# Norm vectors waited for where they are used, loads of the sample group issued earlier, and GpSimd adding up the convolution's pages and squares before TensorE sums over them

## The chip, the cores and the metric

The kernel runs on all 8 cores of one Trainium2 chip. Each core works on its own share of the batch, with no exchange between cores, and the time is that of the slowest core in microseconds of device time. The profile is one execution, taken on the slowest core.

## The reference

One layer of a hybrid decoder, for a prompt group (8 sequences of 2048 tokens, one per core) and a sample group (128 sequences of 8 new tokens, 16 per core, with stored states). D_MODEL is 1024, the branches are 512 wide.

```python
h = rmsnorm(x, norm_pre_mix);  z = h @ w_in          # ca, cb, hq, hf, hi, hgate, mq, gates
u = ca * sigmoid(cb)
c = causal_dwconv([state_conv | u], conv_w) + conv_b  # width 31, 512 channels
c = silu(layernorm(c, conv_ln_g, conv_ln_b));  p_conv = c @ w_conv_out
o = hgrn2_chunkwise(q, k, v, logf, state)             # 4 heads, 128x128 state
p_hg = (rmsnorm(o) * silu(hgate)) @ w_hg_out
p_mem = softmax(qm @ mem_k) @ mem_v @ w_mem_out       # 256 memory tokens
m = (g0 * p_conv + g1 * p_hg + g2 * p_mem) @ w_out
x = x + rmsnorm(m, norm_post_mix)
x = x + rmsnorm(swiglu(rmsnorm(x, norm_pre_ffn)), norm_post_ffn)
```

The layer norm of `c` runs over the 512 channels, which lie on partitions in four blocks of 128 (pages j = 0 to 3). Its mean and mean square are therefore sums over partitions.

## The kernel before

A core has 17 tiles of 128 tokens: four prompt groups p0 to p3 of four tiles, and the sample group s of one tile. The text also calls them G0 to G3 and G4. There are three stages, and each goes over the groups in this order: (1) projections, the three branches, with results stored to DRAM as `hT_d` and `br_d`; (2) gates, output projections of the branches and `w_out`; (3) the FFN. Every engine runs a hand-written program, in order, and waits on counters of the others. Weights of stages 2 and 3 are converted to bf16 in DRAM by GpSimd's DMAs (`to_bf16`), 36 pieces spread over stages 1 and 2.

**Stage 1, a prompt group.** `stage_proj` projects f and q (per head), then runs the column sums of the group before (`ln_sums`), then v, cb/ca (per j), mq and hgt. `stage_tiles` then runs four tiles: recurrence, attention, and parts of the convolution; J = 0 (pages 0 and 1) ends in the second tile, J = 1 (pages 2 and 3) in the fourth. ScalarE writes the convolution's pages `LF(G, j)` in fp32 (`conv_out_`, L1027). GpSimd squares them (`squares`, L1707, addition L1712) into `LK`. One group later TensorE multiplies a matrix of ones by the pages and by the squares; helper `mm`, L477, makes the matmuls here and nearly everywhere:

```python
mm(bank(4)[:, 0:G.W], [(ones32[:], LF(G, j)) for j in range(4)])
mm(bank(5)[:, 0:G.W], [(ones32[:], LK(G, j)) for j in range(3 if G.kind == "p" else 4)])
```

One fp32 matmul of these shows as two passes in the trace, so a prompt group has 7 x 2 = 14. VectorE makes mean and variance of the sums (`ln_center`, L1306 to L1312) between `decay(2)` and `decay(3)` of the next group's `stage_proj`; ScalarE takes the root (`ln_root`, L948), VectorE the reciprocal (L1316) and the product (L1322), ScalarE the silu (L942, `cT_ready`). In `stage_proj` four PSUM banks go round; `gated(j)` (VectorE, L1351 or L1353) frees the bank of `ca` j. The order of VectorE there is decay 0, 1, 2, center, decay 3, gated 0, reciprocal, gated 1, scale, gated 2, gated 3, windows (L1362 to L1373). A decay is a scan (L1337), a small copy (L1340), a product (L1342) and a reciprocal (L1343); GpSimd then multiplies (L1675).

On ScalarE the copy of mq (L1006) of a group waits until the third branch store of the group before has landed (`br_out[2]`). GpSimd in `stage_tiles` takes, per tile: root of the next group's tile (L1625, L1627), `o_root` (L1697, L1699), in the second and fourth tile `squares`, then one or two `to_bf16`. VectorE's `norm_h` (L1263) waits for the root.

**Stage 1, the sample group.** The convolution needs the stored inputs: SyncE loads `sconvT` (L1829) after everything of the prompt groups, and ScalarE copies it to `ubs` (L1108) at the head of `stage_sample`. TensorE waits for that copy and runs the convolution (L605). ScalarE then takes the pages, root, `keys(0)` (L1120), `state_bf(0)` and `(1)` (L1127), silu, and waits for the stores of o_ncs. GpSimd waits for the convolution and for p3's convolution branch in DRAM, loads keys and values (`keys_in`, L1730, `values_in`, L1733), and multiplies the states by their decays (L1756). VectorE adds to them (L1521). SyncE issues, in this order: states 0 to 3, o_nhp, states 4 to 7 (L1832), p3's branch store (L1802), 16 small o_ncs stores (L1854), `slice_in(0)` to `(3)` between pairs of state stores (L1836), `load2(G0)` (hT2 L1877, br2 L1880), slices 4 and 5, the sample's branch stores, slices 6 and 7 (L1839), `load2(G1)`, `wo2` (L1896), `gain(gPost)`, `gain(gFfn)`, `gain(gA)` (L1770, each waits until it has landed, L1771), then x2 tiles.

**Stage 2.** For each group, d = 0 to 7 and three branches: 8 gate matmuls and 4 projection matmuls; d needs slice d. ScalarE makes the tanh (L1203), VectorE product and sum (L1567, L1570, L1576). Tiles of the group before go through `w_out_tile`, `post` (L1544, L1547) and `pre_ffn` (L1553) in between. At the head of VectorE's stage 2 stand two waits, outside any function:

```python
dve.wait_ge(*gain_in.at(1))
dve.wait_ge(*gain_in.at(2))
```

## Time and profile before

| what | value |
|---|---|
| median of 2 runs | 1482.23 us (1478.54 to 1485.92) |
| profiled execution | 1477.3 us |
| its span on the slowest core (3) | 1475.7 us |
| spans of the eight cores | 1460.7 to 1475.7 us |
| mean granted TensorE clock, core 3 | 0.943 |
| TensorE, VectorE, ScalarE, GpSimd busy | 86%, 45%, 35%, 15% |
| stage 1, prompt groups | about 38 to 462 us |
| sample group | about 462 to 582 us |
| stage 2 begins, runs on | 588.9, 622.95 us |

A busy share is an average over the span. The 40 slices of the page show where an engine is idle, the table of stretches puts numbers on that, the chain of waits names what the end of the work hung on, and the timelines show the single waits. Idle time of an engine other than the one that sets the pace costs nothing.

### The profile page before, as it was taken

What the parts mean: (1) busy time and instruction counts of PE and PEld (TensorE: products, weight loads), DVE (VectorE), ACT (ScalarE), POOL (GpSimd) and SP (SyncE); (2) the same over time, 40 slices, a digit from 0 to 9 for tenths busy, and PEclk for the clock granted to TensorE, in tenths of its full rate; (3) what the DMA queues carried; (4) which work ended last, traced back from release to release, by engine and by line L of the source; (5) the groups of instructions that cost most, each with busy time, mean ns of one, the idle gap of its engine ahead of it and who ended that gap; (6) DMA issues with size and microseconds to landing.
All of it is one profiled execution on the core that took longest, in us unless ns stands there. A gap on an engine that the chain in (4) does not pass through costs nothing.

```text
span 1475.7 us, 23515 instructions; the slowest of 8 cores (1460.7 to 1475.7 us)
## 1 busy us (share of the span) xinstructions
PE 1271.6 (86%) x8260; PEld 639.7 (43%) x8260; DVE 657.4 (45%) x1017; ACT 511.4 (35%) x1087; POOL 218.6 (15%) x353
## 2 busy tenths in 40 slices
PE   1797988988988445399998999789999999999997
PEld 0344434444445333144443444544444444444445
DVE  5626857867956254044554555441121121122122
ACT  3338647568466263022332333331111111111111
POOL 6403223223232041000110110110000000000000
PEclk9899999999998665599999999999999999999998
DMA  9975955947829989701648231499020030030020
GB/s 198 184 134 84 147 99 103 169 102 103 156 53 123 218 290 318 275 27 16 184 103 211 58 104 57 132 282 336 10 98 8 1 122 21 1 114 30 0 93 30
DMA packets 47519, 176.98 MB, mean 120 GB/s; under 512 B 12251, under 2 KB 13275, under 8 KB 37405
## 3 DMA queue, kind: packets, MB, share of 16 engines
q0 software_dynamic: 11520, 55.06, 24.8%
q1 hardware_dynamic: 35885, 120.42, 24.4%
q8 instruction: 70, 1.15, 0.3%
q14 instruction: 44, 0.36, 0.1%
HBM read 182.86 MB, written 77.20 MB: 176 GB/s over the span
## 4 chain that ended last, share of the span: by engine, by line
PE 71%; DMA 9%; DVE 7%; issue 5%; ACT 4%; POOL 1%; another core or an unknown queue 1%; SPq 0%; DVEq 0%; ACTq 0%; POOLq 0%
PE Q L477 56%; PE Q L873 11%; DMA arena<-sconvT 3%; DMA arena<-gains 2%; PE Q L603 1%; DMA arena<-w1q 1%; DMA h_d<-arena 1%; ACT arena L1058 1%; DVE stat L1443 1%; DVE arena L1434 1%; DMA br_d<-arena 1%; ACT arena L900 1%; DMA x_d<-arena 1%; DVE arena L1263 1%; DVE arena L1455 1%
## 5 line engine op out<-in xcount | busy, mean ns | idle before, releaser
L477 PE MATMUL Q<-arena 128*128 128x512 bf16 (+3 forms) x5096 | 942.0, 346 | 106.5 <-DVE arena L1567 31.6
L477 PEld LDWEIGHTS Q<-arena 128*128 128x128 bf16 x5096 | 461.0, 101 | 583.5 <-issue 146.0
L1614 DVE TENSOR_TENSOR arena<-arena,Q 128x512 bf16<-128x512 f32 (+1 forms) x110 | 66.6, 607 | 265.1 <-PE Q L477 263.1
L873 PE MATMUL Q<-arena 128*128 128x512 bf16 x748 | 162.3, 379 | 0.0
L1245 ACT ACTIVATE arena<-Q 128x512 f32<-128x512 f32 (+1 forms) x110 | 58.6, 533 | 282.0 <-PE Q L477 278.8
L1625 POOL TENSOR_SCALAR stat<-stat 128x1 f32<-128x1 f32 x70 | 18.7, 267 | 867.2 <-ACT arena L900 866.2
L1203 ACT ACTIVATE arena<-Q 128x512 f32<-128x512 f32 (+1 forms) x120 | 63.3, 533 | 206.3 <-PE Q L477 186.4
L1567 DVE SCALAR_TENSOR_TENSOR arena<-arena,Q 128x512 f32<-128x512 f32 (+1 forms) x120 | 70.8, 604 | 123.4 <-PE Q L477 66.1
L873 PEld LDWEIGHTS Q<-arena 128*128 128x128 bf16 x748 | 73.1, 98 | 88.1
L900 ACT ACTIVATE arena<-Q 128x1024 bf16<-128x1024 f32 x34 | 34.8, 1024 | 158.6 <-PE Q L873 118.9
L1596 DVE SCALAR_TENSOR_TENSOR arena<-Q,stat,gA 128x1024 f32<-128x1024 f32 x17 | 21.8, 1282 | 111.4 <-POOL stat L1627 111.4
L603 PE MATMUL Q<-arena 64*64 64x512 bf16 x992 | 65.6, 406 | 0.5 <-issue 0.4
L1343 DVE RECIPROCAL arena<-arena 128x512 f32<-128x512 f32 (+1 forms) x20 | 57.3, 2863 | 0.0
L1544 DVE SCALAR_TENSOR_TENSOR arena<-Q,stat,arena 128x1024 f32<-128x1024 f32 x17 | 21.8, 1282 | 63.0 <-POOL stat L1627 63.0
L1443 DVE TENSOR_REDUCE stat<-Q 128x2 f32<-128x512 f32 x32 | 22.0, 688 | 55.4 <-PE Q L641 55.4
L1675 POOL TENSOR_TENSOR arena<-arena 128x512 f32<-128x512 f32 (+1 forms) x20 | 28.7, 1437 | 112.1 <-DVE arena L1343 112.1
L1627 POOL TENSOR_TENSOR stat<-stat,powc 128x1 f32<-128x1 f32 x70 | 42.5, 608 | 10.4
L900 ACT ACTIVATE arena<-arena 128x1024 bf16<-128x1024 f32 x36 | 38.2, 1060 | 11.1 <-DVE arena L1547 6.3
L603 PEld LDWEIGHTS Q<-arena 64*64 64x64 bf16 x992 | 28.4, 113 | 26.3 <-issue 10.4
L1693 POOL TENSOR_TENSOR arena<-arena,hgb 128x512 f32<-128x512 f32 x17 | 21.5, 1266 | 107.4 <-ACT arena L1022 107.4
L1058 ACT ACTIVATE arena<-Q,stat 128x256 f32<-128x256 f32 x64 | 30.1, 480 | 13.7 <-DVE stat L1445 13.6
L486 PE MATMUL Q<-identb,arena 128*128 128x128 bf16 x152 | 13.6, 242 | 19.5 <-DVE arena L1263 19.5
(169 smaller groups left out, 1073.8 us busy)
## 6 DMA issues: line engine op xcount, KB each, us to landing
b_late<-w_late POOLq DMA_DIRECT2D x27, 1024.0 KB, 16.8
arena<-x_all SPq DMA_DIRECT2D x34, 512.0 KB, 5.0
arena<-b_late SPq DMA_DIRECT2D x10, 1024.0 KB, 15.7
arena<-b_late SPq DMA_DIRECT2D x8, 1152.0 KB, 15.2
x_d<-arena SPq DMA_DIRECT2D x17, 512.0 KB, 7.0
arena<-x_d SPq DMA_DIRECT2D x17, 512.0 KB, 3.3
y<-arena SPq DMA_DIRECT2D x17, 512.0 KB, 2.6
arena<-b_late SPq DMA_DIRECT2D x13, 512.0 KB, 18.6
```

Of the source, the lines that this page charges most:

```text
L477: ins = pe.matmul(out, lhsT=a, rhs=b, start=(start and i == 0), stop=(stop and i == n - 1))
L603: ins = pe.matmul(bank(bs[i])[cols, :], lhsT=diag[j][rows, k, :], rhs=UB[rows, j, k:k + 512], start=(k == 0), stop=(k == 30))
L873: ins = pe.matmul(bank(b), lhsT=act3(j)[:, 128 * tt:128 * tt + 128], rhs=wfd[:, j, 512 * hf:512 * hf + 512], start=(j == 0), stop=(j == 21))
L900: act.activation(out=junk, in_=src, func=AF.Square, accum_out=nst(nst_of[n])[0]).then_inc(*ss_ready.up(n))
L1058: ins = act.activation(out=thp(u % 2)[:, 256 * e:256 * e + 256], in_=bank(7)[:, 256 * e:256 * e + 256], func=AF.Exp, bias=mx[:, e:e + 1], ...
L1203: act.activation(out=th2(n % 4)[:, 0:G.W], in_=bank(n % 2)[:, 0:G.W], func=AF.Tanh, scale=0.5).then_inc(*th_ready.up(G.name, "g", n))
L1245: act.activation(out=sg3(j % 2)[:, 0:G.W], in_=bank(2 * (j % 2))[:, 0:G.W], func=AF.Silu).then_inc(*sg_ready.up(G.name, j))
L1343: dve.reciprocal(Fp(G, h), P).then_inc(*own(G.name, "rP", h))
L1443: dve.tensor_reduce(out=mx, in_=bank(7).rearrange("p (h m) -> p h m", h=2), axis=AX.X, op=ALU.max).then_inc(*own(G.name, "max", u))
L1567: dve.scalar_tensor_tensor(A if br == 0 else t_, t_, 1.0, pr, op0=ALU.add, op1=ALU.mult).then_inc(*own(G.name, "gp", n))
L1614: dve.tensor_tensor(act3(j)[:, 0:G.W], sg3(j % 2)[:, 0:G.W], bank(2 * (j % 2) + 1)[:, 0:G.W], op=ALU.mult).then_inc(*act_ready.up(G.name, j))
L1627: pool.tensor_tensor(b, a, powc[:, 0:1], op=ALU.pow).then_inc(*rstd_ready.up(n))
```

## The change

Three groups of edits.

1. Norm vectors: VectorE's two waits for the gains move into `post(0)` and `pre_ffn(0)`.
2. Early loads and order: sconvT is loaded in the store loop of p3, and its copy by ScalarE is in the sample's `stage_proj`. On SyncE p3's branch store and the o_ncs stores go ahead of states 4 to 7, a wait for that branch store goes, and `load2(G0)` goes ahead of `slice_in(2)`. On ScalarE the sample's root comes after `keys(0)` and the first states, and the wait for the o_ncs stores before the first exponentials.
3. Column sums: for a prompt group GpSimd adds the four pages to one and the four squares to one. TensorE sums over one page each, 4 passes for 14, and waits for GpSimd ahead of both. GpSimd has one operation more at J = 0 and four more at J = 1. The sample group keeps its sums.

The diff, shortened:

```diff
             def ln_sums(G):
                 pe.wait_ge(*conv_evac.at(G.name, 3))
-                take(4)
-                mm(bank(4)[:, 0:G.W], [(ones32[:], LF(G, j)) for j in range(4)])
-                take(5)
                 if G.kind == "p":
                     pe.wait_ge(*csq_ready.at(G.name))
-                mm(bank(5)[:, 0:G.W], [(ones32[:], LK(G, j)) for j in range(3 if G.kind == "p" else 4)]).then_inc(*sums_done.up(G.name))
+                take(4)
+                mm(bank(4)[:, 0:G.W], [(ones32[:], v) for v in ([LK(G, 1)] if G.kind == "p" else [LF(G, j) for j in range(4)])])
+                take(5)
+                mm(bank(5)[:, 0:G.W], [(ones32[:], v) for v in ([LK(G, 0)] if G.kind == "p" else [LK(G, j) for j in range(4)])]).then_inc(*sums_done.up(G.name))
...
+                if G.kind == "s":
+                    act.wait_ge(*sconv_in.at(0))
+                    act.activation(out=ubs[:, :, :, 0:30], in_=sconvf.rearrange("p j (s r) -> p j s r", s=16), func=AF.Copy, scale=2.0
+                                   ).then_inc(*conv_evac.up("sconv"))
                 for j in range(4):
                     act.wait_ge(*proj_done.at(G.name, "cb", j))
...
-                ln_root(G)
                 act.wait_ge(*tr_done.at("k", "s", 0))
                 keys(0)
                 state_bf(0)
                 state_bf(1)
+                ln_root(G)
                 for j in range(4):
                     ln_silu(G, j)
-                act.wait_ge(*conv_out.at("all"))
...
             def post(ti):
                 dve.wait_ge(*rstd_ready.at(("w", ti)))
+                if ti == 0:
+                    dve.wait_ge(*gain_in.at(1))
...
-            dve.wait_ge(*gain_in.at(1))
-            dve.wait_ge(*gain_in.at(2))
...
                 if J == 0:
+                    if G.gi:
+                        pool.wait_ge(*br_out[0].at(G.gi - 1))
+                    for c in range(2):
+                        pool.wait_ge(*conv_evac.at(G.name, c))
+                        step(pool.tensor_tensor(LK(G, c), LF(G, c), LF(G, c), op=ALU.mult), "sq", c)
                     pool.wait_ge(*pool_step.at(G.name, "sq", 1))
-                    pool.tensor_tensor(LK(G, 0), LK(G, 0), LK(G, 1), op=ALU.add).then_inc(*pool_step.up(G.name, "sq", 2))
-                    pool.wait_ge(*pool_step.at(G.name, "sq", 2))
+                    step(pool.tensor_tensor(LK(G, 0), LK(G, 0), LK(G, 1), op=ALU.add), "ss", 1)
+                    pool.wait_ge(*pool_step.at(G.name, "ss", 1))
+                    step(pool.tensor_tensor(LK(G, 1), LF(G, 0), LF(G, 1), op=ALU.add), "sum", 1)
                 else:
-                    ins.then_inc(*csq_ready.up(G.name))
+                    for c in (2, 3):
+                        pool.wait_ge(*conv_evac.at(G.name, c))
+                        step(pool.tensor_tensor(LK(G, 2), LF(G, c), LF(G, c), op=ALU.mult), "sq", c)
+                        pool.wait_ge(*pool_step.at(G.name, "sq", c))
+                        step(pool.tensor_tensor(LK(G, 0), LK(G, 0), LK(G, 2), op=ALU.add), "ss", c)
+                        pool.wait_ge(*pool_step.at(G.name, "ss", c))
+                    step(pool.tensor_tensor(LK(G, 2), LF(G, 2), LF(G, 3), op=ALU.add), "sum", 2)
+                    pool.wait_ge(*pool_step.at(G.name, "sum", 2))
+                    pool.tensor_tensor(LK(G, 1), LK(G, 1), LK(G, 2), op=ALU.add).then_inc(*csq_ready.up(G.name))
...
                 store_hT(GROUPS[G.gi + 1])
+                if G.gi == 3:
+                    sp.wait_ge(*h_ready.at(16))
+                    sp.dma_start(out=sconvf, in_=sconvT).then_inc(*sconv_in.up(0))
...
-            for b in range(4, 8):
-                state_in(b)
             sp.wait_ge(*cT_ready.at("p3", 3))
             store_br(0, GROUPS[3], cTp)
-            sp.wait_ge(*br_out[0].at(3))
             sp.wait_ge(*dve_step.at("s", "ut"))
             for s_ in range(16):
                 sp.dma_start(out=o_ncs[s_, 22:30, :], in_=thp(0)[8 * s_:8 * s_ + 8, :]).then_inc(*conv_out.up("all" if s_ == 15 else s_))
+            for b in range(4, 8):
+                state_in(b)
...
             state_store(3)
+            sp.wait_ge(*conv_evac.at("sconv"))
+            load2(GROUPS[0])
             slice_in(2)
```

## Rows read from the trace of the kernel before

**Rows 1.** Page: engine list; granted TensorE clock in 40 slices, tenths.

```profile
...
PE 1271.6 (86%) x8260; PEld 639.7 (43%) x8260; DVE 657.4 (45%) x1017; ACT 511.4 (35%) x1087; POOL 218.6 (15%) x353
...
PEclk9899999999998665599999999999999999999998
...
```

**Rows 2.** Stretches: length, busy us of PE, PEld, DVE, ACT, POOL; clock, DMA share, GB/s.

```profile
...
550.00:583.00 33.00, 17.53 (x264) 14.10 (x264) 18.04 (x43) 13.10 (x44) 6.16 (x6) 0.60 1.01 321
583.00:623.00 40.00, 9.68 (x33) 3.75 (x34) 0.89 (x2) 2.37 (x5) 0.00 (x0) 0.59 0.86 296
...
```

**Rows 3.** Chain of waits, 460 to 620: start us, us, what.

```profile
...
463.34 37.23 DMA arena<-sconvT
...
595.98 21.67 DMA arena<-gains
...
```

**Rows 4.** Timeline, TensorE, 480 to 640: start, us, line, what, idle before.

```profile
...
484.65 9.35 PE L477 MATMUL Q<-arena 128*128 128x128 bf16 x64 [1.71 <-DVE arena L1353]
503.18 2.45 PE L605 MATMUL Q<-arena 64*64 64x128 bf16 x82 [9.18 <-ACT arena L1108]
...
515.94 1.28 PE L605 MATMUL Q<-arena 64*64 64x128 bf16 x40 [2.23 <-issue]
...
581.82 0.58 PE L628 MATMUL Q<-identb,arena 128*128 128x128 bf16 x4 [1.60 <-DVE arena L1434]
588.89 9.63 PE L477 MATMUL Q<-arena 128*128 128x512 bf16 x32 [6.48 <-DMA arena<-br_d]
622.95 17.22 PE L477 MATMUL Q<-arena 128*128 128x512 bf16 x67 [24.43 <-DVE arena L1567]
...
```

**Rows 5.** Timeline, TensorE, projection of group p1 and column sums of p0.

```profile
...
167.77 6.17 PE L477 MATMUL Q<-arena,ones 128*128 128x512 f32 x14
173.78 16.57 PE L477 MATMUL Q<-arena 128*128 128x512 bf16 x76
...
```

**Rows 6.** Timeline, SyncE's DMA issues, sample group and after.

```profile
...
477.78 29.88 SPq L1832 DMA_DIRECT2D arena<-shg  x4
...
584.97 7.93 SPq L1839 DMA_DIRECT2D arena<-b_late  x2
...
```

**Rows 7.** Timeline, ScalarE, sample group.

```profile
...
500.65 1.81 ACT L1108 ACTIVATE arena<-arena 128x1920 bf16<-128x1920 f32 x1 [5.31 <-DMA arena<-sconvT]
...
527.68 2.00 ACT L1127 CAST arena<-arena 128x1024 bf16<-128x1024 f32 x2
...
```

**Rows 8.** Timeline, VectorE, three stretches (p0's tiles, p1's and the sample's projection).

```profile
...
139.25 1.28 DVE L1263 SCALAR_TENSOR_TENSOR arena<-arena,stat,gA 128x1024 bf16<-128x1024 f32 x1
...
158.25 1.22 DVE L1337 TENSOR_TENSOR_SCAN arena<-startp,arena 128x512 f32<-128x512 f32 x1 [2.98 <-ACT arena L973]
159.58 0.18 DVE L1340 COPY decs<-arena 128x16 f32<-128x16 f32 x1
...
171.33 0.99 DVE L1340 COPY decs<-arena 128x16 f32<-128x16 f32 x1
...
190.36 0.63 DVE L1351 SCALAR_TENSOR_TENSOR arena<-arena,Q 128x512 bf16<-128x512 f32 x1
...
474.57 0.69 DVE L1306 TENSOR_SCALAR arena<-Q 128x512 f32<-128x512 f32 x1 [3.72 <-PE Q L477]
...
```

**Rows 9.** Timeline, GpSimd: squares, root, key multiplication, first keys of the sample.

```profile
...
134.72 1.28 POOL L1712 TENSOR_TENSOR arena<-arena 128x512 f32<-128x512 f32 x1
...
138.14 0.56 POOL L1627 TENSOR_TENSOR stat<-stat,powc 128x1 f32<-128x1 f32 x1
...
152.18 1.04 POOL L1707 TENSOR_TENSOR arena<-arena 128x512 f32<-128x512 f32 x1 [2.50 <-ACT arena L1027]
...
170.29 1.99 POOL L1675 TENSOR_TENSOR arena<-arena 128x512 f32<-128x512 f32 x1 [4.04 <-DVE arena L1343]
...
520.14 0.60 POOL L1730 DMA_DIRECT2D arena<-b_kt  x1 [23.40 <-DMA br_d<-arena]
...
```

**Rows 10.** Waits in the projection of p1: for whom, us, times, longest.

```profile
...
ACT arena L1006 <- DMA br_d<-arena: 10.9, 1, 10.9
...
```

More of the change, by code:

```diff
@@ L1839, in slice_in, with load2 @@
                 sp.dma_start(out=rb(w2off(d), 4608), in_=b_late[:, O_SLICE + 4608 * d:O_SLICE + 4608 * d + 4608]).then_inc(*w2_in[d].up(0))
+            def load2(G):
+                if G.gi >= 2:
+                    sp.wait_ge(*proj_done.at(GROUPS[G.gi - 2].name, "p", 23))
+                sp.wait_ge(*hT_out.at(G.gi))
+                sp.dma_start(out=hT2(G), in_=hT_d[G.gi, :, :, 0:G.W]).then_inc(*hT2_in[G.gi % 2].up(G.gi))
+                for b in range(3):
+                    sp.wait_ge(*br_out[b].at(G.gi))
+                    sp.dma_start(out=br2(G, b), in_=br_d[b, G.gi, :, :, 0:G.W]).then_inc(*br2_in[G.gi % 2].up(G.gi, b))
             sp.wait_ge(*sums_done.at("p3"))
@@ L1870, in sync_program @@
             state_store(7)
-            def load2(G):
-                if G.gi >= 2:
-                    sp.wait_ge(*proj_done.at(GROUPS[G.gi - 2].name, "p", 23))
-                sp.wait_ge(*hT_out.at(G.gi))
-                sp.dma_start(out=hT2(G), in_=hT_d[G.gi, :, :, 0:G.W]).then_inc(*hT2_in[G.gi % 2].up(G.gi))
-                for b in range(3):
-                    sp.wait_ge(*br_out[b].at(G.gi))
-                    sp.dma_start(out=br2(G, b), in_=br_d[b, G.gi, :, :, 0:G.W]).then_inc(*br2_in[G.gi % 2].up(G.gi, b))
-            sp.wait_ge(*conv_evac.at("sconv"))
-            load2(GROUPS[0])
             slice_in(4)
```

18 lines of the change are left out of this document (6 added, 12 removed).

## The prediction

> **What bounds the kernel now.** I read the page first: its engine list, then its slices. TensorE is busy for 86% of the span and no other engine for half of it, so time is won only where TensorE stands still or where its own work shrinks. The 40 slices of 37 us show where it stands still: in the 14th to the 17th the granted clock falls from nine tenths to five and six [rows 1]. That is the sample group of the first stage and the passage to the second stage. The table by stretches puts numbers to it: TensorE is busy 17.5 of 33 us, then 9.7 of 40 [rows 2]. The same rows show the DMA engines 86 to 101% busy there at 296 to 321 GB/s, so whether a transfer can come earlier matters too.
>
> Next the chain of waits, for what stands in those holes. There are two transfers: sconvT, 37 us, and the first of two gains, 21.7 us [rows 3]. TensorE's own timeline tells what each costs. It waits 9.2 us for ScalarE's copy of sconvT before the sample convolution. After the sample group's last transposes (581.8, over at 582.4) it waits 6.5 us for the first tiles of the second stage, runs 32 matmuls in 9.6 us, then waits 24.4 us for VectorE [rows 4], and VectorE at that time stands before its two gain waits at the head of the stage. The gains are used only in `post` and `pre_ffn` of tile 0, a whole group later.
>
> The rest of the kernel is dense. In the projection of each later group, TensorE runs the column sums in fp32: 14 passes in 6.0 us, since the next matmuls start at 173.78 [rows 5].
>
> **The change part by part.**
>
> *Gain waits moved into tile 0, loads of group 0 earlier.* Before, work of the second stage resumes for good at 622.95 with 9.6 us already done: as if it had begun at 613.3 without a hole. After, hT2 and br2 of group 0 are issued after the fourth state store instead of after the eighth, over 20 us earlier, so they are there when the sample group ends. Were that end still 582.4, the gain would be 613.3 - 582.4 = 30.9 us. What is late next? Per d the second stage takes 3 x 12 matmuls; at the 0.218 us of one matmul in a dense stretch (76 in 16.57 us, [rows 5]) that is 7.9 us, 63 us for group 0. Slice 6 is needed 47 us after the start, group 1's tiles at 63, `wo2` about 70, the gains at about 75. Before, all of these were in when the work resumed at 622.95, 40.5 us after the end of the sample group. Slice 6 is issued 2.6 us after that end and slice 7 within 10.5 [rows 6]; even with the 37 us that sconvT took [rows 3] they are there at 40 and 48, before 47 and 55. So nothing takes the place of the wait. The clock has to climb back once instead of twice: 32 matmuls in 9.63 us and 67 in 17.22 are 2.7 us each above 0.218. I take 1 us for it, bounds 0 and 2.7.
>
> *sconvT earlier.* It is issued behind the store of the last hT, in the tile stage of p3, some 30 us before its old 463.3 [rows 3]. With its old 37 us it is in by about 470, and ScalarE wants it only after p3's column sums, which were over at 474.5 [rows 8]: about covered. The copy itself (1.8 us, [rows 7]) moves from behind the projection to ahead of the first `cb` tanh, where ScalarE is what TensorE waits for. There the shorter column sums of p3 help: 10 of 14 passes go, 4.3 us, and VectorE has waited 3.7 us for them [rows 8]. So the tanh comes 3.7 - 1.8 = 1.9, say 2 us earlier, and the projection ends at 492.0 instead of 494.0 (484.65 + 9.35, [rows 4]). The convolution then starts at 492 instead of 503.2: 11.2 us.
>
> *Order of ScalarE in the sample group.* Keys and the first states go ahead of the root. Before, the state copies start at 527.7 [rows 7], 10.5 us after the convolution's last matmul; GpSimd's decays and VectorE's first state sums hang on them. After, they start at some 4.5 us after it, and VectorE is next held by its own layer norm, which ends where it did: about 2.5 us gained, bounds 0 and 3.5. The wait for the sample's o_ncs stores moves behind other work and is worth nothing beside that.
>
> *Keys, values and states.* GpSimd issues the first keys at 520.1, when p3's branch store has landed [rows 9], 2.9 us after the convolution ends at 517.2 [rows 4]. That store stood behind four state loads whose issue took 29.9 us [rows 6]. After, it goes ahead of them and lands before the convolution ends at about 506, so the keys move with it. The states 4 to 7 are issued behind 16 small stores, and ScalarE takes them only after the first keys are used. Sum for the sample group: 11.2 + 2.5 = 13.7 us. But 2.5 MB for group 0 now run beside keys and values on engines that are full [rows 2]; at 300 GB/s that is 8 us of transfer. Some of it may reach keys or values with little slack, so I take 12 us; bounds 0 and 16 (13.7 and the last gap inside the convolution, 2.2 us, [rows 4]).
>
> The Trainium skill, DMA: Bandwidth & Descriptors, section Queues, rings and completion order, says that each DMA engine serves the queues it has work for in turn, packet by packet. By that rule GpSimd's keys keep their share against whatever SyncE has queued, and the 13.7 would stand; the shares in the stretches can't show which queue gets them.
>
> *Column sums.* TensorE's work falls by 10 x 0.43 = 4.3 us per prompt group, 17.2 in all, but not all of it is on the path. In the projections of G1 to G3 VectorE is close behind: `gated(1)` ends at 191.0 [rows 8], and TensorE needs its bank for the last `ca`, which started 88 matmuls after 173.78, at about 193.0 [rows 5]. So it can come forward by 2.0 us. In G1 even that is lost, because ScalarE waits 10.9 us for p0's third branch store [rows 10], whatever TensorE does. In G3 the VectorE chain of windows sets the end, for about 0.8. Gain: 0 + 2.0 + 0.8 = 2.8 us (p3's is counted above).
>
> *GpSimd's additions.* A square takes 1.04 us, an addition 1.28 [rows 9]. J = 1 goes from two squares to two squares and four additions with waits between: 2 x 1.17 + 4 x 1.43 = 8.1 us (some 0.14 of wait behind each), from 152.2 to 160.3. TensorE wants the result at 167.8 [rows 5]: 7.5 us of cover. For p3 the f and q matmuls ahead of the sums are 64 of 128 columns instead of 512, so some 7 us of the cover are gone; 0 to 1 us is left, and an overrun there costs what it is long. The two weight conversions issued behind it come 5 us later; what they convert is read only a stage later. J = 0 gains one addition, 1.4 us less a wait of 0.5 that goes; behind it stands the root of the third next tile, over at 138.7, and VectorE takes it at 139.25 with 0.5 us to spare [rows 8, 9]. So 0.5 to 0.9 us later, three times: 2 us lost.
>
> The price that no row shows is what the new operations do to VectorE. The rows nearest: a copy of 128x16 takes 0.99 us instead of 0.18 when a GpSimd multiplication runs, and that multiplication 1.99 where an addition takes 1.28 [rows 8, 9]. J = 1's additions fall into a stretch where VectorE waits for ScalarE, so I take 0.3 us per group, 1 in all. From below it is nothing. From above: each of the 20 new operations stops VectorE for 2.0 us, 40 us.
>
> The Trainium skill, SBUF — State Buffer, section SBUF: two separate sides, calls the port pair of VectorE and GpSimd an exclusive lock, held for the full instruction while the other blocks. The 0.99 us copy agrees. By that rule the upper end is the right one wherever VectorE holds the path; my 1 us rests on its idle time there.
>
> **The sum** against the profiled execution, 1477.3 us with a span of 1475.7: 30.9 + 1 + 12 + 2.8 - 2 - 1 = 43.7, so 1433.6. The median of the runs before is 1482.2, 4.9 higher, one run at 1478.5; I add 1 for that: 1434.
>
> **The rivals.**
> - *The sample group gives nothing* (0.20). The loads pulled ahead collide on full DMA engines [rows 2] and keys or values come later by what the convolution won; the gain at the passage remains. 1434 + 12 = 1446. For it: in these stretches every byte competes. Against: sconvT's megabyte leaves this stretch for an emptier one.
> - *A second wait behind the first* (0.07). The start of the second stage depends on slices or `wo2` after all, for 10 to 20 us of the 31: 1444 to 1454.
> - *More than forecast* (0.09). The 13.7 us are had in full, the clock comes back without a loss, G1's store lands 2 us sooner and GpSimd's additions cost nothing: 1434 - 4 - 1.7 - 2 - 3 = 1423.
> - *No faster, or slower* (0.03). GpSimd's 20 operations hold VectorE. This eats the 48 us from 2.4 us per operation on, and makes the kernel 2% slower (30 us more) from 3.9 us. At 2.0 each, with all on the path, 1434 + 39 = 1473. Against: VectorE idles 3.0 us beside the J = 1 chain, and nothing in the trace holds it for over a microsecond. The lock of the page above is this mechanism.
> - *The forecast* (0.61): 1424 to 1444.
>
> The range reaches from 1422, most of the better case, to 1449, the whole first rival. A measurement here tells about 2% from no change; 2% below 1482 is 1452.6. The forecast, the first rival, the better case and most of the second lie under it: faster 0.94, within 2% 0.05, slower 0.01.
>
> **What would show it.** Profile after: no gain transfer in the chain near 600; TensorE idle under 2 us between the sample group's last transposes and the second stage; those transposes at 568 to 572; the sample convolution starting near 492 with no wait for L1108's copy; 4 fp32 passes in 1.7 us per prompt group, and no TensorE wait on GpSimd but at most 1 us at p3; the G1 wait for br_d longer by about 2 us; keys issued by 508. I am wrong if waits on kt_in or vs_in appear in the sample group, if slices 4 to 7 stop TensorE in group 0, or if VectorE's decay operations in the projections stretch by over a microsecond.

## The result, and the profile after

| | before | after |
|---|---|---|
| median of the compared runs | 1481.07 us | 1438.42 us |
| ratio to before, 95% interval | | 0.9712 [0.9684, 0.9739] |
| profiled execution, and its span | 1477.3, 1475.7 us | 1437.2, 1435.6 us |
| TensorE busy | 1271.6 us | 1248.0 us |
| first w_out transposes, which follow group 0 of the second stage | 707.56 us | 671.17 us |

The change makes the kernel 2.9% faster, some 43 us by the medians, 40.1 between the two profiled executions; both were core 3. 1434 was forecast, with 1422 to 1449 as range. Every ratio here and below compares executions in which both halves of the chip ran at their usual clock. The page after, its engine list and granted clock, answers to [rows 1]. The slow slices are three where there were four, with sevens and fives instead of sixes and fives:

```profile
PE 1248.0 (87%) x8220; PEld 626.6 (44%) x8220; DVE 660.5 (46%) x1017; ACT 512.1 (36%) x1087; POOL 248.8 (17%) x373
...
PEclk9899989999999755899999999899999999999999
```

TensorE's timeline of the changed kernel, from the sample group's projection into the second stage (start us, us, line, what, idle time before and what ended it), answers to [rows 4]:

```profile
479.91 9.87 PE L477 MATMUL Q<-arena 128*128 128x128 bf16 x64 [1.16 <-DVE arena L1355]
489.70 2.28 PE L605 MATMUL Q<-arena 64*64 64x128 bf16 x122
497.69 3.97 PE L605 MATMUL Q<-arena 64*64 64x128 bf16 x126 [5.71 <-issue]
...
524.60 4.66 PE L477 MATMUL Q<-arena 128*32 128x256 bf16 x32 [3.16 <-DMA arena<-b_kt]
...
538.89 3.57 PE L477 MATMUL Q<-arena 128*32 128x256 bf16 x16 [6.65 <-DMA arena<-b_kt]
...
557.77 3.57 PE L477 MATMUL Q<-arena 128*32 128x256 bf16 x16 [3.76 <-DMA arena<-b_kt]
...
580.53 0.59 PE L628 MATMUL Q<-identb,arena 128*128 128x128 bf16 x4 [1.59 <-DVE arena L1436]
580.97 90.36 PE L477 MATMUL Q<-arena 128*128 128x512 bf16 x412
671.17 0.61 PE L831 MATMUL Q<-identb,arena 128*128 128x128 bf16 x8
```

Three things are to be seen. The passage to the second stage is closed: 412 matmuls follow the transposes with no wait among them, where 6.5 and 24.4 us were lost. The wait of 9.2 us before the sample convolution is gone too, and it starts at 489.70 instead of 503.18. But the sample group ends only 1.3 us earlier, and three waits for cached keys (`b_kt`), 13.6 us in all, are in it that [rows 4] did not have. The chain of waits of the changed kernel, 490 to 557, names what set that end (start us, us, what):

```profile
490.70 21.23 DMA br_d<-arena
...
512.55 0.60 POOL arena L1745
...
522.22 18.09 DMA o_nhs<-arena
...
540.83 0.49 POOL arena L1748
541.40 15.91 DMA arena<-b_kt
```

55 of these 67 us are three transfers in a row: p3's branch store, then a store of finished states, for which GpSimd waits before its next values and keys, then those keys. In the kernel before, the store at that place took 6.8 us, not 18.1 (its chain):

```profile
532.33 6.79 DMA o_nhs<-arena
```

What SyncE had issued beside it in the changed kernel (its timeline): states 4 to 7 just ahead of it, group 0's loads 11 to 15 us behind it.

```profile
491.12 18.94 SPq L1876 DMA_DIRECT2D o_ncs<-arena  x16
510.11 2.03 SPq L1848 DMA_DIRECT2D arena<-shg  x4
...
520.58 1.97 SPq L1852 DMA_DIRECT2D o_nhs<-arena  x2
...
533.51 0.45 SPq L1861 DMA_DIRECT2D arena<-hT_d  x1
534.05 1.58 SPq L1864 DMA_DIRECT2D arena<-br_d  x3
```

The prompt's column sums read in its waits and timelines. GpSimd beside p0's tiles, `o_root` (its reciprocal root) behind J = 0 and then the chain of J = 1, answers to [rows 9]:

```profile
139.41 2.22 POOL L1703 TENSOR_TENSOR stat<-stat,powc 128x4 f32<-128x4 f32 x1
...
152.74 1.04 POOL L1724 TENSOR_TENSOR arena<-arena 128x512 f32<-128x512 f32 x1 [2.71 <-ACT arena L1031]
153.92 1.26 POOL L1726 TENSOR_TENSOR arena<-arena 128x512 f32<-128x512 f32 x1
...
159.44 2.00 POOL L1730 TENSOR_TENSOR arena<-arena 128x512 f32<-128x512 f32 x1
```

TensorE and VectorE in p1's projection, where p0's sums are taken, answer to [rows 5, 8]. TensorE's last wait there in the kernel before, then the changed kernel:

```profile
205.86 10.00 PE L477 MATMUL Q<-arena 128*128 128x512 bf16 x32 [4.28 <-ACT arena L1006]
```

```profile
168.33 1.88 PE L477 MATMUL Q<-arena,ones 128*128 128x512 f32 x4
...
182.93 19.11 PE L477 MATMUL Q<-arena 128*128 128x512 bf16 x80 [2.37 <-ACT arena L982]
207.22 3.14 PE L477 MATMUL Q<-arena 128*128 128x512 bf16 x7 [5.17 <-ACT arena L1010]
```

```profile
158.81 1.57 DVE L1339 TENSOR_TENSOR_SCAN arena<-startp,arena 128x512 f32<-128x512 f32 x1 [3.24 <-ACT arena L973]
160.48 0.99 DVE L1342 COPY decs<-arena 128x16 f32<-128x16 f32 x1
```

The sums are 4 passes in 1.9 us where they were 14 in 6.2. Behind them TensorE gives most of the saved 4.3 us back to ScalarE's evacuations: 2.4 us where it had not waited, and 5.2 us where it had waited 4.3. GpSimd's chain is over at 161.4, 6.9 us before TensorE wants it; meanwhile VectorE's scan takes 1.57 us instead of 1.22 and its small copy 0.99 instead of 0.18.

**Where the 40.1 us came from.** I took the same event in both timelines and kept the differences:

| up to | before | after | earlier by |
|---|---|---|---|
| first matmul | 38.48 | 37.42 | 1.1 |
| end of p3's tiles | 461.8 | 459.05 | 2.8 |
| sample group's last transposes | 581.82 | 580.53 | 1.3 |
| second stage, as if begun without a hole | 613.3 | 580.97 | 32.3 |
| first w_out transposes | 707.56 | 671.17 | 36.4 |
| end of the span | 1475.7 | 1435.6 | 40.1 |

So the prompt stage gave 1.7 of its own, the sample group lost 1.5, the passage gave 31.0, the clock behind it 4.1, and everything behind group 0 of the second stage 3.7. In that last part TensorE's waits for VectorE's product (L1571, before L1567) and for ScalarE's tanh (L1205, before L1203) are 13.0 us, before 16.6; one wait of 3.66 us for the tanh, at 798 in the kernel before, is gone.

### The profile page after: what moved, and what is told of

Its sections match the earlier page's. It is cut to its first block, busy times and chain, and to the rows that moved or that the text cites. A ratio compares the mean times of both kernels' runs of the same rounds, so it can differ in the third digit from the quotient of the medians.

```text
span 1435.6 us, 23474 instructions; the slowest of 8 cores (1422.1 to 1435.6 us)
## 1 busy us (share of the span) xinstructions
PE 1248.0 (87%) x8220; PEld 626.6 (44%) x8220; DVE 660.5 (46%) x1017; ACT 512.1 (36%) x1087; POOL 248.8 (17%) x373
## 4 chain that ended last, share of the span: by engine, by line
PE 66%; DVE 10%; DMA 7%; issue 7%; ACT 5%; POOL 3%; another core or an unknown queue 1%; DVEq 0%; SPq 0%; ACTq 0%; POOLq 0%
PE Q L477 52%; PE Q L873 11%; DVE arena L1345 2%; PE Q L603 1%; DMA br_d<-arena 1%; DMA o_nhs<-arena 1%; DMA arena<-w1q 1%; DMA h_d<-arena 1%; DMA arena<-b_kt 1%; DVE arena L1339 1%; ACT arena L1062 1%; ACT arena L900 1%; DMA arena<-x_all 1%; DVE arena L1436 1%
## 5 line engine op out<-in xcount | busy, mean ns | idle before, releaser
L477 PE MATMUL Q<-arena 128*128 128x512 bf16 (+3 forms) x5096 | 942.6, 346 | 98.5 <-DMA arena<-b_kt 13.6
L1629 POOL TENSOR_SCALAR stat<-stat 128x1 f32<-128x1 f32 x70 | 19.1, 272 | 822.0 <-ACT arena L900 821.0
L1205 ACT ACTIVATE arena<-Q 128x512 f32<-128x512 f32 (+1 forms) x120 | 63.3, 533 | 168.3 <-PE Q L477 152.4
L1571 DVE SCALAR_TENSOR_TENSOR arena<-arena,Q 128x512 f32<-128x512 f32 (+1 forms) x120 | 70.9, 604 | 90.0 <-PE Q L477 69.4
L603 PE MATMUL Q<-arena 64*64 64x512 bf16 x992 | 59.9, 378 | 0.6 <-issue 0.4
L1559 DVE SCALAR_TENSOR_TENSOR arena<-arena,stat 128x1024 bf16<-128x1024 f32 x17 | 21.8, 1284 | 18.5 <-POOL stat L1631 18.5
```

The lines of the kernel that those rows point to most:

```text
L477: ins = pe.matmul(out, lhsT=a, rhs=b, start=(start and i == 0), stop=(stop and i == n - 1))
L603: ins = pe.matmul(bank(bs[i])[cols, :], lhsT=diag[j][rows, k, :], rhs=UB[rows, j, k:k + 512], start=(k == 0), stop=(k == 30))
L1205: act.activation(out=th2(n % 4)[:, 0:G.W], in_=bank(n % 2)[:, 0:G.W], func=AF.Tanh, scale=0.5).then_inc(*th_ready.up(G.name, "g", n))
L1571: dve.scalar_tensor_tensor(A if br == 0 else t_, t_, 1.0, pr, op0=ALU.add, op1=ALU.mult).then_inc(*own(G.name, "gp", n))
```

## The experiments

Every ratio is to the kernel before, on the same chip. The changed kernel's two measurements (0.9712, and 0.9758 in the repeat) come from two sets of runs. The repeat ran beside the states-first, store-first and deferred kernels. For the others a comparison with the changed kernel goes over two ratios, each on its own chip, and is as wide as their intervals.

**1. The gain waits alone.** The kernel before; the diff moves the two waits and nothing else.

```diff
@@ post(ti)
                 dve.wait_ge(*rstd_ready.at(("w", ti)))
+                if ti == 0:
+                    dve.wait_ge(*gain_in.at(1))
@@ pre_ffn(ti)
                 dve.wait_ge(*rstd_ready.at(("x", ti)))
+                if ti == 0:
+                    dve.wait_ge(*gain_in.at(2))
@@ head of VectorE's second stage
-            dve.wait_ge(*gain_in.at(1))
-            dve.wait_ge(*gain_in.at(2))
```

> The kernel before with one edit: the two gain waits stand in tile 0 of post and pre_ffn. Theory A (the gain waits held nearly all that was won): TensorE starts the second stage at 588.9 as before, the 24.4 us wait and the second climb of the clock go, and the wait at the h2 store two groups later shrinks; 24.4 + 2.7 + up to 5 = 27 to 32 us less than the kernel before, so a ratio near 0.980. The 6.5 us wait for br2 stays. Theory B (the early loads of group 0 are what lets the second stage run on): slices or tiles of group 1 stop TensorE inside the second stage once it no longer waits for the gains, and less than 15 us are won, a ratio above 0.990.

Measured: 0.9854 [0.9829, 0.9878], 21.6 us less, some 5 us under the 27 to 32 that theory A had named. TensorE's timeline of this kernel:

```profile
585.36 0.58 PE L628 MATMUL Q<-identb,arena 128*128 128x128 bf16 x4 [1.60 <-DVE arena L1434]
591.74 88.53 PE L477 MATMUL Q<-arena 128*128 128x512 bf16 x403 [5.79 <-DMA arena<-br_d]
```

The wait for VectorE is gone and the wait for `br_d` stands, as theory A has it, and nothing stops TensorE inside group 0, against theory B. These two moved waits are half of the change's gain. From the start of the second stage to the w_out transposes it takes 90.3 us, the changed kernel 90.2, the kernel before 118.7. Without the hole of 24.4 that is 94.2. So the hole cost 4.0 us beyond its own length, in matmuls run while the granted clock was still below 1. Taken in the same way over all eight cores, group 0 takes 93.5 us in the kernel before, 90.8 in the changed one and 90.8 with the gain waits alone: 2.7 us in the mean.

**2. The column sums alone, and everything but them.** The first kernel is the one before with the changed `ln_sums` and `squares`; the second is the changed one with these two functions as before.

```diff
@@ ln_sums(G), the first kernel; the second has it the other way round
-                mm(bank(4)[:, 0:G.W], [(ones32[:], LF(G, j)) for j in range(4)])
+                mm(bank(4)[:, 0:G.W], [(ones32[:], v) for v in ([LK(G, 1)] if G.kind == "p" else [LF(G, j) for j in range(4)])])
```

> The kernel before with the column sums of the change alone: 4 passes for 14 on TensorE, 20 more GpSimd operations. Theory A (by the terms of the prediction): 2 us in p2's projection, 0.8 in p3's, up to 3 in the sample's, less 2 for roots that come late and 1 for VectorE: 0 to 5 us less, ratio 0.997 to 1.000. Theory B (TensorE's 17 us count in full): ratio 0.988. Theory C (GpSimd's operations hold VectorE): slower by 5 us or more, ratio above 1.003.

> The changed kernel with the column sums of before. Theory A: the waits and the loads make the difference, so it is 0 to 5 us slower than the changed kernel, some 37 to 43 us faster than before, ratio 0.971 to 0.975. Theory B (the sums carry a good part, and with the sample's projection ending earlier they count more): ratio 0.980 or above.

Measured: 1.0002 [0.9969, 1.0034] and 0.9766 [0.9741, 0.9792]; the changed kernel has 0.9712 and, the second time, 0.9758 [0.9713, 0.9803]. Alone the sums are worth nothing to within 5 us either way. That is the edge of theory A; B (0.988) and C (slower by 5 us or more) lie outside. Within the changed kernel they are worth between 1 and 8 us by the two ratios' middles, which is no more than the spread between the changed kernel's two measurements, and the repeat's interval holds nothing too. The second result lies between its two theories. Alone, 17 us less work on TensorE bring nowhere near 17.

**3. Group 0's loads late.** The changed kernel with the loads behind the eighth state store, as before. If these 2.5 MB disturb keys and values, the sample group gets shorter.

```diff
-            sp.wait_ge(*conv_evac.at("sconv"))
-            load2(GROUPS[0])
             slice_in(2)
...
             state_store(7)
+            sp.wait_ge(*conv_evac.at("sconv"))
+            load2(GROUPS[0])
```

> The changed kernel with group 0's hT2 and br2 loaded after the eighth state store, as before. In the changed kernel the sample group's keys land late (TensorE waits 13.6 us for them) and its last transposes come only 1.3 us earlier than before though its convolution begins 13.5 us earlier. Theory A (those 13.6 us come from the convolution branch's store and the state loads ahead of it, not from group 0's loads): the sample group ends within 3 us of 581, and TensorE waits some 6 us for br2 at the start of the second stage: 3 to 8 us slower than the changed kernel. Theory B (group 0's 2.5 MB crowd out the keys, the first rival of the prediction): the sample group ends 8 us or more earlier, about 573, and the kernel is as fast as the changed one or faster.

Measured: 0.9791 [0.9767, 0.9816]. The wait for `br_d`, 5.2 us, is back at 588.09, and one of three waits for keys is gone (7.2 us instead of 13.6). The group does not end 8 us earlier, as theory B would have it, but at 582.3. Against the changed kernel's two ratios late is worse by 0.3 to 0.8%, 5 to 12 us; the interval of the repeat holds no difference too. So early loads probably pay, and not beyond doubt. They lengthen the way from keys to end by 0.8 to 1.6 us (see the means over eight cores below) and spare the wait of 5.2.

**4. sconvT late.** The changed kernel, with load and copy of sconvT where they were.

```diff
@@ ScalarE, stage_proj
-                if G.kind == "s":
-                    act.wait_ge(*sconv_in.at(0))
-                    act.activation(out=ubs[:, :, :, 0:30], ...
@@ ScalarE, stage_sample: the same three lines at its head
@@ SyncE: sconvT's load behind the last branch stores of p3
```

> The changed kernel with sconvT loaded after everything of p3 and copied at the head of stage_sample, as before. Theory A (from keys on the sample group is bound by the bytes of the DMA engines, 313 to 333 GB/s in every variant): the convolution begins 10 to 13 us later, near 502, the keys 5 to 8 us later, and the kernel is 3 to 8 us slower than the changed one. Theory B (my prediction's term: a microsecond of convolution is a microsecond of time): 10 to 13 us slower.

Measured: 0.9770 [0.9727, 0.9813]. The convolution waits 12.8 us for the copy and starts at 502.50; yet the kernel is 0.6% slower than the changed one by its first measurement, and 0.1% by its repeat. Of the 13 us by which the convolution comes earlier, 2 to 9 reach the end by these ratios, and their intervals hold none too. Theory B, 10 to 13 us, is not borne out.

**5. The order of the transfers.** First the changed kernel once more, unaltered; then states 4 to 7 ahead of p3's branch store; then the opposite, with states 2 and 3 and the o_nhp store behind it, and the second keys issued ahead of the first values; then slices 1 to 5 behind the last state store.

```diff
@@ states first
+            for b in range(4, 8):
+                state_in(b)
             sp.wait_ge(*cT_ready.at("p3", 3))
             store_br(0, GROUPS[3], cTp)
@@ store first
-            for b in range(4):
+            for b in range(2):
                 state_in(b)
...
             store_br(0, GROUPS[3], cTp)
+            for b in range(2, 4):
+                state_in(b)
@@ slices late
-            slice_in(1)
-            slice_in(2)
-            slice_in(3)
-            slice_in(4)
-            slice_in(5)
+            for d in range(1, 6):
+                slice_in(d)
```

> The changed kernel unaltered, for a comparison on the same chip with the three that follow. All theories: a ratio to the kernel before near 0.971, convolution of the sample group at about 489, its last transposes near 581, keys issued near 512.

> The changed kernel with states 4 to 7 issued ahead of p3's convolution branch store, as before the change. Theory A (in the sample group everything after the convolution waits for keys, and the keys wait for that store to land, 21 us after its issue, behind what SyncE issued ahead of it): two more megabytes ahead of the store make it land and the keys start 5 us or more later, and the kernel is 3 to 8 us slower than the changed one. Theory B (the DMA engines are simply full and the order of the same bytes is a wash): within 2 us of the changed one.

> The changed kernel with states 2 and 3 and o_nhp issued behind p3's convolution branch store, and the second keys ahead of the first values on GpSimd's queue. Theory A (the store's place in SyncE's queue decides): it has one megabyte ahead of it instead of two and a quarter, keys are issued 4 to 8 us earlier, the second keys land 9 us earlier against their issue, 4 to 9 us faster than the changed kernel. Theory B (full engines, order a wash): within 2 us.

> The changed kernel with the weight slices 1 to 5 (5.8 MB) behind the last state store of the sample group; slice 0 stays. They are needed 7.9 us apart once the second stage runs. Theory A (bytes bound the sample group from 510 on): 4 to 5 MB fewer at 325 GB/s are 12 to 15 us of transfer, the waits for keys (7.6 to 13.6 us) go, 6 to 12 us faster than the changed kernel, with a wait of 0 to 4 us for slice 1. Theory B (what bounds is the chain of keys, buffers and state stores, each waiting for the one before): under 3 us.

The unaltered kernel had its keys at 507.8 and its last transposes at 571.6, where 512 and 581 were expected. Measured: 0.9758 [0.9713, 0.9803], 0.9730 [0.9684, 0.9777], 0.9723 [0.9679, 0.9766] and 0.9707 [0.9672, 0.9742]. None can be told from another, so the 3 to 8 us slower and 4 to 9 us faster of the first two theories A are not seen; the late slices' theory A, 6 to 12 us, stays open between the two measurements of the changed kernel. With the states first the keys go out at 517.70 instead of 507.79, and the group ends only 4 us later (575.7 for 571.6). With the store first, three waits for keys of 7.6 us in all become one of 11.7. Order moved the wait to another transfer and gave no time that these runs can show.

**6. Fewer bytes.** The last three tiles of p3 and the sample's projection each issue conversions of FFN weights on GpSimd, six in all, which are needed only in the third stage. They move into the second stage by themselves, since its tiles convert what is left. The second kernel adds the late slices of experiment 5.

```diff
-                to_bf16(1)
+                if G.kind == "p":
+                    to_bf16(1)
@@ after each tile
-                        to_bf16(2 if tt % 2 else 1)
+                        if not (G.gi == 3 and tt >= 1):
+                            to_bf16(2 if tt % 2 else 1)
```

> The changed kernel with six weight conversions of the FFN (6 MB written, 12 read) moved out of p3's last three tiles and the sample's projection into the second stage, where TensorE is dense and the DMA engines are mostly idle. Theory A (bandwidth in the sample group is the bound there): p3's branch store lands within 10 us of its issue, keys are issued when the convolution ends, about 506, TensorE's waits for keys fall from 13.6 us to under 5: 6 to 12 us faster than the changed kernel. Theory B (the queue of SyncE itself, its states and small stores, is the bound): the conversions run on GpSimd's own queue and taking them away gives under 3 us.

> The same with six FFN weight conversions moved into the second stage as well. Theory A: what the conversions gave (about 10 us, from the convolution's fetch gaps and keys issued at its end) adds to the slices: 12 to 20 us faster than the changed kernel, ratio to the kernel before 0.958 to 0.963. Theory B (both free the same wait): no more than the better of the two, ratio near 0.968.

Measured: 0.9690 [0.9651, 0.9729] and 0.9676 [0.9641, 0.9710]. The first is 0.7% under the changed kernel run beside it (10 us; the intervals overlap by a little), the second 0.8% under it, and 0.4% under its first measurement. The late slices alone, on the chip of the second kernel, have 0.9707, so there the conversions add 0.3%, within the intervals. The 12 to 20 us of that kernel's theory A did not come. The DMA view of 440 to 510, packets, MB and share of the 16 engines per queue; first the changed kernel:

```profile
DMA packets 2388, 10.27 MB, mean 147 GB/s; under 512 B 225, under 2 KB 723, under 8 KB 1613
...
q0 software_dynamic: 864, 6.29, 75.1%
q1 hardware_dynamic: 1517, 3.88, 18.8%
...
br_d<-arena SPq DMA_DIRECT2D x3, 512.0 KB, 21.2
```

The same view of the kernel without the six conversions:

```profile
q1 hardware_dynamic: 2124, 5.42, 23.9%
...
q0 software_dynamic: 12, 0.10, 0.4%
...
br_d<-arena SPq DMA_DIRECT2D x3, 512.0 KB, 3.6
```

The conversions were 75% of the load: 0.751 x 70 / 6.29 = 8.4 us of all 16 engines per MB written, where the plain transfers take 0.188 x 70 / 3.88 = 3.4. The MB are those of the bf16 result; the fp32 source is twice as long, so per MB read it is 4.2. Without them a branch store lands 3.6 us after its issue, not 21.2, on all eight cores 2.7 to 3.8 us against 18.8 to 23.4 (11.8 to 17.2 in the kernel before). This and the keys, issued as the convolution ends, are as theory A had them; the waits for keys, 6.7 us, did not fall under 5. The convolution itself loses less too (TensorE's timeline, against 5.71 and 4.50 us in the changed kernel; the keys no longer wait for the store):

```profile
496.15 2.28 PE L605 MATMUL Q<-arena 64*64 64x128 bf16 x122
500.02 0.24 PE L605 MATMUL Q<-arena 64*64 64x128 bf16 x2 [1.60 <-issue]
500.47 3.05 PE L605 MATMUL Q<-arena 64*64 64x128 bf16 x124 [0.20 <-issue]
505.20 0.58 PE L724 MATMUL Q<-identb,arena 128*128 128x128 bf16 x4 [1.68 <-issue]
```

**7. p0's store freed as well.** The last kernel, with the two conversions behind p0's last tile moved too, and two per tile in the second stage's first five tiles. It asks whether the wait for `br_d` in p1's projection is made by conversions, as the late keys were.

```diff
-                        if not (G.gi == 3 and tt >= 1):
+                        if not (G.gi == 3 and tt >= 1 or G.gi == 0 and tt == 3):
@@ second stage
-                to_bf16(1)
+                to_bf16(2 if ti < 5 else 1)
```

> The same with the two conversions behind p0's last tile moved to the second stage too, where its first five tiles take two each. They stand beside p0's branch stores, for which ScalarE waits 11.8 us and TensorE 5.2 us in p1's projection. Theory A (those stores share the engines with the conversions; the wait hides what shorter column sums give there): the wait goes, 5 to 10 us more than the run before it. Theory B (the stores wait for the hT store ahead of them in SyncE's queue): under 2 us more.

Measured: 0.9917 [0.9880, 0.9954], 2.5% slower than the kernel it is made from. The stretches of this kernel (length, busy us of PE, PEld, DVE, ACT, POOL; clock, DMA share, GB/s) show a gain and a larger loss; ahead of them the first stretch in the kernel it is made from:

```profile
153.00:205.00 52.00, 44.08 (x200) 19.48 (x200) 45.10 (x41) 22.07 (x34) 16.00 (x19) 0.99 0.99 146
```

```profile
153.00:205.00 52.00, 49.62 (x221) 22.03 (x219) 44.98 (x40) 29.01 (x46) 16.04 (x19) 0.97 0.55 115
...
660.00:700.00 40.00, 40.00 (x199) 18.64 (x198) 21.81 (x27) 13.69 (x23) 7.02 (x15) 1.00 0.96 135
700.00:740.00 40.00, 3.51 (x17) 1.37 (x14) 0.54 (x2) 1.19 (x2) 0.00 (x0) 0.59 0.91 144
```

In p1's projection the engines of the DMA are 55% busy instead of 99%, ScalarE's wait for `br_d` is gone, and TensorE is busy 49.6 of 52 us where the kernel it is made from has 44.1. Its second stage begins at 562.16 against 569.26. So theory A holds for the wait. Then TensorE stands for 38 us (its timeline, and below it SyncE's, which says why):

```profile
741.74 3.43 PE L477 MATMUL Q<-arena 128*128 128x512 bf16 x8 [38.23 <-DVE arena L1571]
```

```profile
661.05 0.33 SPq L1863 DMA_DIRECT2D arena<-hT_d  x1
661.49 2.97 SPq L1866 DMA_DIRECT2D arena<-br_d  x3
664.56 0.49 SPq L1926 DMA_DIRECT2D x_d<-arena  x1
735.24 0.33 SPq L1919 DMA_DIRECT2D arena<-x_all  x1
```

The store of x_d stands behind 2.5 MB of loads for a later group, while two conversions at a time fill the engines at 135 to 144 GB/s. Its landing frees the buffer for the next x_all load, which is issued 70 us later. VectorE waits for that load, TensorE for VectorE. It is so on every core in some measure: the slowest x_d store between 600 and 800 lands after 27 to 71 us, and after 9 to 11 us in the kernel it is made from, where the store stands behind the same loads with one conversion at a time. Neither theory had this loss.

**The sample group in all kernels.** From TensorE's and GpSimd's timelines: when the convolution starts, when the first keys are issued, when the last transposes start, and the two lengths between.

| kernel | conv | keys | end | conv to keys | keys to end |
|---|---|---|---|---|---|
| before | 503.2 | 520.1 | 581.8 | 17.0 | 61.7 |
| gain waits alone | 505.0 | 523.7 | 585.4 | 18.8 | 61.7 |
| sums alone | 500.8 | 519.9 | 579.9 | 19.1 | 60.0 |
| changed, loads late | 497.5 | 517.8 | 582.3 | 20.3 | 64.5 |
| changed | 489.7 | 512.6 | 580.5 | 22.9 | 68.0 |
| changed, repeat | 487.6 | 507.8 | 571.6 | 20.2 | 63.8 |
| changed, sums as before | 491.1 | 512.6 | 578.9 | 21.6 | 66.3 |
| changed, sconvT late | 502.5 | 515.5 | 582.0 | 13.0 | 66.5 |
| states first | 487.9 | 517.7 | 575.7 | 29.8 | 58.0 |
| store first | 487.7 | 506.2 | 574.8 | 18.5 | 68.6 |
| slices late | 492.3 | 512.6 | 577.0 | 20.3 | 64.4 |
| six conversions deferred | 496.2 | 504.2 | 570.8 | 8.1 | 66.6 |
| both | 495.6 | 502.6 | 568.8 | 7.0 | 66.2 |
| both, p0's store freed | 488.0 | 496.7 | 561.7 | 8.7 | 65.0 |

Each row is the slowest core of its own trace, which is not always the same core, and the row of the deferred conversions ends only 0.8 us before the repeat's. The mean over all eight cores of each trace is steadier:

| mean of eight cores | end | conv to keys | keys to end |
|---|---|---|---|
| before | 574.8 | 21.7 | 59.9 |
| changed, loads late | 572.9 | 22.1 | 64.2 |
| changed | 573.6 | 22.9 | 65.8 |
| changed, repeat | 568.7 | 21.9 | 65.0 |
| states first | 571.6 | 29.7 | 57.1 |
| six conversions deferred | 557.9 | 6.7 | 65.8 |

Three things follow. With the deferred conversions the group ends some 11 us earlier than in the repeat, and the way to the keys is short on every core (5.7 to 8.8 us); the same holds with the late slices, 558.2 against 569.6. About half of these 11 us reach the end: the mean span of the eight cores falls by 5.6 and 5.3 us. Where the rest goes no run separates. The way from keys to end is 5 to 6 us longer in the changed kernel than before, and only 0.8 to 1.6 us of that go when group 0's loads are late. All of it goes when states 4 to 7 are issued ahead of the branch store; then the keys come as much later. The store of states for which GpSimd waits shows the same: it lands after 6 to 11 us in the kernel before and with the states first, after 11 to 19 in the changed kernel and its repeat.

## Why the prediction was right, and where it was not

The direction, the main cause and the total held: 1434 forecast, 1438.4 measured. The terms did less well. The sample group was 12 us of the forecast and gave none on the profiled core; the total came out near because the clock, the prompt stage, a start 1.1 us earlier and the end of the work gave some 10 us more than their terms. That part is luck.

- *The passage, 30.9 us: right.* It gave 31.0. The two waits alone gave 21.6, and nothing took their place: slices, `wo2`, group 1's tiles and the gains were all in time, and 412 matmuls run without a wait. "A second wait behind the first" is refuted.
- *The clock, 1 us within 0 to 2.7: mis-sized.* It is 4.0 on the profiled core, by the length of the first group at 94.2 against 90.2 us, and 2.7 in the mean of eight cores. I had left one whole climb of 2.7 us in the new kernel. It has less: from 581 to 600 its clock is 0.93 and 85 matmuls take 19.0 us, 0.5 above 0.218 each, where before the clock was 0.74 in the first 10 us, fell to 0.54 in the hole and was 0.85 in the 17 us after it.
- *The sample group, 12 us: failed.* The convolution came 13.5 us earlier, rather more than the 11.2 forecast (2.8 of it were there before the group began). The step that failed is the sentence that p3's branch store, once ahead of the state loads, "lands before the convolution ends at about 506, so the keys move with it". It was issued at 490.70 and took 21.2 us, because the queue was not the only thing it waited for: the engines were full of conversions, and without them it took 3.6. The keys came 7.6 us earlier, not 12. From keys to end the group then took 68.0 us instead of 61.7. Of 13.5 us, 5.9 went at the store and 6.3 behind the keys, and 1.3 are left; the prompt stage had brought 2.8, so the group itself lost 1.5. Waits on `kt_in` appeared, the sign I had named for being wrong.
- *The repeat is milder.* The same kernel's second trace has the keys at 507.8 and the last transposes at 571.6, both where the forecast had them. Its group began at 457.6, 4.2 us earlier than before, so the group itself won 6.0: half of the 12 at best.
- *The first rival.* A sample group that gives nothing is its outcome, but not its mechanism. It blamed the loads pulled ahead, and those are group 0's 2.5 MB: they are issued at 533.5, when the first of the three waits for keys is over and the second's transfer has been under way for 20 of its 25 us, and they cost 0.8 to 1.6 us in the mean of eight cores. What came behind the keys instead were states 4 to 7, which the change had moved there and the sum had at nothing; with them first, keys to end falls to 58.0. That they delay the state store is shown by that run; how much of it is their bytes and how much the later keys is not separated.
- *Order of ScalarE, 2.5 us in those 12: not had.* The state copies start at 509.1, 7.5 us after the convolution's last matmul where I had named 4.5, and VectorE's first state sums come 11.7 us earlier, less than the convolution's 13.5. Two things took it: GpSimd, which must multiply first, stood before its keys until the branch store had landed, and VectorE's product behind the root took 3.91 us beside that multiplication instead of 0.90.
- *The page's rule at that place.* The Trainium skill, DMA: Bandwidth & Descriptors, section Queues, rings and completion order, has each engine serve its queues in turn. Beside it stand these rows: the first keys landed 11.6 us after issue and the second 24.8, and a 0.5 MB store 21.2 with the conversions and 3.6 without. A turn in the round did not protect a transfer from a full engine, and the 13.7 us, which by the rule would have stood, were not had. In which order the queues were served no run here shows.
- *Column sums and additions, 2.8 - 2 - 1: right, near nothing.* Alone 1.0002. In p1, as forecast, the wait for `br_d` took it (11.8 us instead of 10.9, 0.9 more where I had named 2). At p3 TensorE waited 0.23 us for GpSimd, inside the 0 to 1. The first group lost 1.6 us: 0.6 of it ahead of the first new operation, and 0.8 around J = 0's additions, within the 0.5 to 0.9 named; `o_root` took 2.22 us there instead of 1.01. The price to VectorE was a copy 0.8 us longer and a scan 0.35 longer beside additions that neither touched before; the next operation of the chain began 1.2 us later in p1, half of it already there before the scan, and the total did not notice. The Trainium skill, SBUF — State Buffer, section SBUF: two separate sides, calls the port pair an exclusive lock; the longer copy and scan agree with it, the 40 us that the upper end made of it did not come, since VectorE idles beside most of these additions.
- *Everything behind group 0, 0 us: missed.* It gave 3.7 us, most of it the one wait of 3.66 us for the tanh that is gone. I had no term for it; no run separates it.

The gaps named "issue" inside the convolution were left as they were in the sum. They grew from 6.7 us in all to 10.2 in the changed kernel, and shrink to 3.5 when the conversions go (8.1, 10.9 and 2.8 in the mean of eight cores).

What stays open: how the 0.5% between the changed kernel's two measurements (0.9712 and 0.9758) comes about; whether the deferred conversions and late slices together beat the deferred conversions alone; and the gain of p0's freed store without its loss in the second stage, for which the conversions would have to go behind the x_d stores one at a time. That was not tried.

The lowest ratio, not told from the deferred conversions alone, is that of the changed kernel with six conversions deferred and five slices late: 0.9676 [0.9641, 0.9710], about 48 us under the kernel before.

## What to carry to other kernels

Put a wait at the first instruction that needs the data, not at the head of the stage: two moved waits gave half of this change. Where the DMA engines are full, as here, an earlier start or another order may only move the wait to the next transfer; count engine time per byte written, as the converting transfers cost two and a half times the plain ones, and move those to a stretch in which the engines idle, one at a time. Read more than the slowest core before you put a difference of a few microseconds down to a cause. Before work is taken from an engine, ask what waits behind it: 17 us less of TensorE's fp32 passes changed nothing measurable, as in p1's projection ScalarE and a store set the pace.

## What the runs showed of the hardware

- A transfer that converts fp32 to bf16 on its way held all 16 DMA engines for 8.4 us per MB written, a plain one for 3.4. In the changed kernel the engines were 99% busy at 146 GB/s (153 to 205) and 99% busy at 333 (530 to 550).
- "Issue" gaps of TensorE, in which it waits for no other engine, were 10.2 us in and right behind the sample convolution beside full DMA engines (98% from 490 to 510), and 3.5 us in the same instructions with the engines 37% busy. That fetching the program suffers from the full engines would fit; it was not tested by itself.
- An x_d store behind 2.5 MB of loads and beside doubled conversions landed 70.6 us after its issue on the slowest core; behind the same loads with single conversions no such store took over 11.4.
- Two profiled executions of the same changed kernel differ by 9 us in where the sample group ends (580.5 and 571.6). In the mean of their eight cores it is 4.9 us. A difference of that size between two timelines needs a ratio beside it.
